# The last layer norm's gain and bias rows spread over the partitions by TensorE instead of by DMA

**Trace summary.** How to read it: one execution, slowest core, us unless ns; L and a number is a source line. 1 busy time by engine, 2 the same in 40 slices (tenths; PEclk the granted TensorE clock), 3 DMA queues, 4 the chain that set the end, 5 groups by cost and what they waited for, 6 DMA issues and landing times.

```text
span 1056.2 us, 12142 instructions
## 1 busy us (share of the span) xinstructions
PE 1019.8 (97%) x5116; PEld 448.6 (42%) x5116; DVE 228.7 (22%) x495; ACT 143.8 (14%) x348; POOL 30.6 (3%) x50
## 2 busy tenths in 40 slices
PE   8999999999999999999999999999999999999997
PEld 7888764333333333332333333333333333233332
DVE  5453652111111111111111112211111111111112
ACT  3312331111111111101110011111111111011102
POOL 1230100000000000000000000000000000000000
PEclk9999999999999999999999999999999999999999
DMA  9894889999999999999999999999999999999995
GB/s 314 274 412 191 267 314 357 432 426 436 431 429 430 433 432 431 431 434 432 431 431 434 431 429 430 431 433 430 431 428 434 432 432 429 434 426 426 428 419 238
DMA packets 40587, 426.21 MB, mean 404 GB/s; under 512 B 6986, under 2 KB 19411, under 8 KB 24036
## 3 DMA queue, kind: packets, MB, share of 16 engines
q1 hardware_dynamic: 38516, 424.12, 95.9%
q10 hardware_dynamic: 2032, 1.53, 0.6%
HBM read 424.59 MB, written 1.05 MB: 403 GB/s over the span
## 4 chain that ended last, share of the span: by engine, by line
PE 69%; DMA 29%; ACT 1%; DVE 0%; issue 0%; SPq 0%; POOL 0%; DVEq 0%; POOLq 0%; ACTq 0%
PE bank L1215 29%; DMA ring<-in_moe_w_up 18%; PE bank L1266 15%; DMA ring<-in_moe_w_gate 11%; PE bank L1195 4%; PE bank L1187 4%; PE bank L871 3%; PE bank L886 2%; PE bank L1061 2%; PE bank L1049 1%; PE bank L1003 1%; PE bank L1257 1%; PE bank L1135 1%; PE bank L964 1%; PE bank L1069 1%; PE bank L1235 1%
## 5 line engine op out<-in xcount | busy, mean ns | idle before, releaser
L1215 PE MATMUL bank<-ring,arena 128*64 128x512 f32 x1980 | 444.5, 601 | 24.5 <-DMA ring<-in_moe_w_up 20.7
L1215 PEld LDWEIGHTS bank<-ring,arena 128*64 128x64 f32 x1980 | 141.3, 138 | 297.3 <-issue 253.6
L1266 PE MATMUL bank<-ring,arena 128*64 128x512 f32 x1024 | 226.8, 595 | 1.5 <-issue 1.5
L1266 PEld LDWEIGHTS bank<-ring,arena 128*64 128x64 f32 x1024 | 71.5, 137 | 151.7 <-issue 150.1
L1663 DVE COPY arena<-bank 128x512 f32<-128x512 f32 x32 | 22.1, 692 | 326.1 <-PE bank L1266 326.1
L756 ACT ACTIVATE arena<-arena 128x512 f32<-128x512 f32 x32 | 20.1, 630 | 451.4 <-DVE arena L1650 451.4
L1195 PE MATMUL bank<-arena 64*128 64x512 f32 x256 | 72.0, 640 | 0.9 <-DVE arena L1663 0.9
L1187 PEld LDWEIGHTS bank<-arena 128*128 128x128 f32 x480 | 58.8, 196 | 22.8 <-issue 22.8
L1657 DVE TENSOR_SCALAR arena<-bank 128x512 f32<-128x512 f32 x32 | 22.1, 692 | 209.2 <-PE bank L1215 209.2
L767 ACT ACTIVATE arena<-bank 128x512 f32<-128x512 f32 x32 | 19.1, 597 | 336.3 <-PE bank L1257 336.3
L1187 PE MATMUL bank<-arena 128*128 128x128 f32 x480 | 64.5, 288 | 0.0
(11 more groups left out here) (281 smaller groups left out, 514.6 us busy)
## 6 DMA issues: line engine op xcount, KB each, us to landing
ring<-in_moe_w_down SPq DMA_DIRECT2D x25, 4096.0 KB, 28.3
ring<-in_moe_w_gate SPq DMA_DIRECT2D x24, 4096.0 KB, 24.7
ring<-in_moe_w_up SPq DMA_DIRECT2D x24, 4096.0 KB, 27.5
ring<-in_moe_w_down SPq DMA_DIRECT2D x10, 2048.0 KB, 16.6
ring<-in_moe_w_gate SPq DMA_DIRECT2D x9, 2048.0 KB, 21.4
ring<-in_moe_w_up SPq DMA_DIRECT2D x9, 2048.0 KB, 15.1
ring<-in_w_in SPq DMA_DIRECT2D x12, 1024.0 KB, 11.9
ring<-in_moe_w_gate SPq DMA_DIRECT2D x8, 1024.0 KB, 17.9
```

The costliest lines, as they stand in the source:

```text
L1215: ins = mm(b[h * SL:(h + 1) * SL, :], (xA[pp], xB)[q][:, k, par * SL:(par + 1) * SL], columns(unit_at(m, kt), h), start=False, stop=kt == ...
L1266: ins = mm(bank[6][h * SL:(h + 1) * SL, :], hidT[:, kt % 4, (kt // 4) * SL:(kt // 4 + 1) * SL], unit_at(2, kt)[:, h * 512:(h + 1) * 512], ...
```

**Timings so far.**

| what | value |
|---|---|
| time, median of 3 runs (lowest to highest) | 1058.4 us (1058.15 to 1058.66) |
| the profiled execution: its time / its span | 1057.99 us / 1056.2 us |
| TensorE matmul busy | 1019.8 us, 97% of the span |
| VectorE / ScalarE / GpSimd busy | 228.7 / 143.8 / 30.6 us |
| DMA | 426.21 MB, mean 404 GB/s; tenths 9 in nearly every slice |
| chain that ended last, by engine | PE 69%, DMA 29%, ACT 1% |

**Task.**

```
h = layer_norm(DEEPNORM_ALPHA * h + mix, ln1_g, ln1_b)
ff = moe_ffn(h, router_w, router_b, w_gate, w_up, b_gate, b_up, w_down, b_down)   # 32 experts, top 4
h = layer_norm(DEEPNORM_ALPHA * h + ff, ln2_g, ln2_b)                              # 256 x 1024
return h[:, N_META:]

def layer_norm(t, g, b):
    mu = mean(t, axis=-1); var = mean(square(t - mu), axis=-1)
    return (t - mu) * rsqrt(var + LN_EPS) * g + b
def clamped_swiglu(a, u):
    a = minimum(a, 7); u = clip(u, -7, 7)
    return a * sigmoid(1.702 * a) * (u + 1)
```

**Patch.** SyncE loads the two rows as rows, into one partition, in expert 18, and the two DMAs to 128 partitions are gone. In experts 30 and 31 TensorE, behind the transposes of the hidden values and ahead of the down product, multiplies a column of ones with one row each (two products of 512 columns into banks 5 and 7), and ScalarE copies both banks to `lnbc`. In the norm the second row's product is left standing in the banks, in place of the product that stood after the last scatter, and the identity products of `keep_clock` come ahead of the waits. VectorE makes tile 0's diagonal, between its two centred halves, and tile 1's variance plus epsilon; GpSimd keeps the two roots.

```diff
--- before.py
+++ after.py
@@ -159,6 +159,7 @@
         ones_b = cut(5184, P, dt=BF16)
         rwb = cut(2048, KT * NE)
         z2 = cut(19392, NT, D)
+        ln2_row = cut(3072, 2, D, parts=1)
 
         logT = cut(7296, NT, P)
         logit = cut(2560, NT, NE)
@@ -266,6 +267,7 @@
         scat = [sem(f"scat{t}") for t in range(NT)]
         var2, rstd2, fin = sem("var2"), sem("rstd2"), sem("fin")
         diag_ok, fin_ps, fin0 = sem("diag_ok"), sem("fin_ps"), sem("fin0")
+        ln2_row_ps, ln2_row_ok = row_ps, h1T_ok
 
         def linker(eng, s):
 
@@ -443,6 +445,8 @@
                     if isinstance(e, int) and (e, m) == (LATE, 0):
                         sp.wait_ge(u_ps, SPARED + 1)
                         sp.dma_start(gain, ln1_g).then_inc(ln1_in, 16)
+                        sp.dma_start(ln2_row[:, 0, :], ln2_g).then_inc(ln2_in, 16)
+                        sp.dma_start(ln2_row[:, 1, :], ln2_b).then_inc(ln2_in, 16)
             experts(0, "early")
             with sp.Fori(1, GAP) as it:
                 experts(it, "early")
@@ -450,9 +454,6 @@
             with sp.Fori(GAP + 1, ROUNDS - 1) as it:
                 experts(it, "late")
             experts(ROUNDS - 1, "late")
-            sp.wait_ge(u_ps, NE - UNROLL + 1)
-            sp.dma_start(lnbc[:, 0, :], ln2_g.broadcast_to([P, D])).then_inc(ln2_in, 16)
-            sp.dma_start(lnbc[:, 1, :], ln2_b.broadcast_to([P, D])).then_inc(ln2_in, 16)
 
             sp.wait_ge(list_ok, 1)
             nx = sp.value_load(xcount[0:1, 0:1], min_val=0, max_val=MAXX)
@@ -554,11 +555,9 @@
             ins.then_inc(rw_ok, 1)
 
             pool.wait_ge(var2, 1)
-            link(root(rstd[:, 0:1], vtmp[:, 0:1], P))
-            nc.gpsimd.tensor_scalar(diag[:, :], ident[:, :], rstd[:, 0:1], None, ALU.mult).then_inc(diag_ok, 1)
-            pool.wait_ge(ssq, 3)
-            link(nc.gpsimd.tensor_scalar(vtmp[:, 1:2], sso[:, 4:5], 1.0 / D, LN_EPS, ALU.mult, ALU.add))
-            root(rstd[:, 1:2], vtmp[:, 1:2], P).then_inc(rstd2, 1)
+            for t in range(NT):
+                pool.wait_ge(var2, t + 1)
+                root(rstd[:, t:t + 1], vtmp[:, t:t + 1], P).then_inc(rstd2, 1)
 
         @block.scalar
         def _(act):
@@ -751,7 +750,7 @@
                                                scale=gq[:, half, k:k + 1])
                 ins.then_inc(xT_ok, 1)
 
-            def tile(n, par, first, second, ahead, tail):
+            def tile(n, par, first, second, ahead, tail, norm_row=None):
                 act.wait_ge(a_ok, n + 1)
                 nc.scalar.activation(s_c, a_c, ACT.Sigmoid, scale=SALPHA).then_inc(sig_ok, 1)
                 if first:
@@ -767,6 +766,12 @@
                 nc.scalar.activation(hidT[:, :, :].rearrange("p c n -> p (c n)"), bank[4][:, :], ACT.Copy).then_inc(hidT_ok, 1)
                 if ahead is not None:
                     xT_evac(n + 2, par, bank[7], xB if par else xA[ahead], n + 1)
+                if norm_row is not None:
+
+                    act.wait_ge(ln2_row_ps, norm_row + 4)
+                    for h, b in enumerate((bank[5], bank[7])):
+                        ins = nc.scalar.activation(lnbc[:, norm_row, h * 512:(h + 1) * 512], b[:, :], ACT.Copy)
+                    ins.then_inc(ln2_row_ok, 1)
 
             xT_evac(0, 0, bank[7], xA[0], None, 2)
             xT_evac(1, 1, bank[6], xB, None)
@@ -776,7 +781,8 @@
                 for k in range(UNROLL):
                     tile(it * UNROLL + k, k % 2, False, False, 1 - k // 2, False)
             for k in range(UNROLL):
-                tile(NE - UNROLL + k, k % 2, False, False, 1 - k // 2 if k < UNROLL - 2 else None, False)
+                tile(NE - UNROLL + k, k % 2, False, False, 1 - k // 2 if k < UNROLL - 2 else None, False,
+                     k - (UNROLL - 2) if k >= UNROLL - 2 else None)
             act.wait_ge(list_ok, 1)
             nx = act.value_load(xcount[0:1, 0:1], min_val=0, max_val=MAXX)
             with act.If(nx > 0):
@@ -802,7 +808,7 @@
             nc.scalar.activation(sso[:, 4:5], sso[:, 2:3], ACT.Identity, bias=sso[:, 3:4]).then_inc(ssq, 1)
             for h in range(2):
                 act.wait_ge(fin_ps, h + 1)
-                nc.scalar.activation(z2[:, 0, h * 512:(h + 1) * 512], bank[4 + h][:, :], ACT.Copy).then_inc(fin0, 1)
+                nc.scalar.activation(z2[:, 0, h * 512:(h + 1) * 512], bank[(5, 7)[h]][:, :], ACT.Copy).then_inc(fin0, 1)
             act.wait_ge(fin0, 2)
             act.dma_start(out[0, 0:P, 512:D], z2[:, 0, 512:D]).then_inc(out_done, 16)
             act.wait_ge(out_done, 16 * 2 * NT)
@@ -1196,6 +1202,12 @@
                              start=isinstance(n, int) and n == 0, stop=False, skip_group_check=True)
                 ins.then_inc(scat[t], 1)
 
+            def norm_rows(r):
+
+                for h, b in enumerate((bank[5], bank[7])):
+                    ins = mm(b[:, :], ones[0:1, :], ln2_row[0:1, r, h * 512:(h + 1) * 512], start=True, stop=True)
+                return ins
+
             def tile(n, par, first, unit_at, arrived, pp, gathers, scatters, late=None):
 
                 def hidden(m, b, free, done):
@@ -1239,6 +1251,7 @@
                 last = isinstance(n, int) and n == NE - 1
                 if last:
                     scatter(n - 1, 0, 1 - par)
+                    pe.wait_ge(ln2_row_ok, 5)
                 hidden(1, bank[5], u_ok, u_ps)
                 if late is not None:
                     pe.wait_ge(cg_ok, late + 1)
@@ -1256,6 +1269,10 @@
                 for c in range(4):
                     ins = tr(bank[4][:, c * P:(c + 1) * P], row_group(u_c, c, 2), ident[:, :])
                 ins.then_inc(hidT_ps, 1)
+                if isinstance(n, int) and NE - 2 <= n < NE:
+
+                    pe.wait_ge(ln2_in, 32)
+                    norm_rows(n - (NE - 2)).then_inc(ln2_row_ps, 1)
                 if scatters and not last:
                     scatter(n - 1, 1, 1 - par)
                 pe.wait_ge(selGT_ok, n + 1)
@@ -1347,15 +1364,15 @@
                     tile(i + NE, 0, False, lambda u, r: slot(u)[:, r, :], arrived, 0, None, False)
                     for t in range(NT):
                         scatter(i + NE, t, 0)
-
-            pe.wait_ge(ln2_in, 32)
-            for h in range(2):
-                mm(bank[4 + h][:, :], ones[0:1, :], lnbc[0:1, 1, h * 512:(h + 1) * 512], start=True, stop=False)
-            keep_clock(bank[7], 5)
+                norm_rows(1)
+
+            keep_clock(bank[6], 5)
+            pe.wait_ge(ln2_row_ok, 6)
             pe.wait_ge(diag_ok, 1)
             for h in range(2):
                 pe.wait_ge(cen, 2 * NT + h + 1)
-                mm(bank[4 + h][:, :], diag[:, :], z2[:, 0, h * 512:(h + 1) * 512], start=False, stop=True).then_inc(fin_ps, 1)
+                mm(bank[(5, 7)[h]][:, :], diag[:, :], z2[:, 0, h * 512:(h + 1) * 512], start=False, stop=True,
+                   skip_group_check=True).then_inc(fin_ps, 1)
 
         @block.vector
         def _(dve):
@@ -1714,7 +1731,7 @@
                     weigh(i + NE, e, 0, j)
                     tile(i + NE, 0, False, None, None)
 
-            dve.wait_ge(ln2_in, 32)
+            dve.wait_ge(ln2_row_ok, 6)
 
             def centred(t, h, mean, op):
                 at = slice(h * 512, (h + 1) * 512)
@@ -1726,14 +1743,18 @@
             link(ins)
             link(nc.vector.bn_aggr(mv[:, 0, :], stats[:, 0:2, :]))
             ts(vtmp[:, 0:1], mv[:, 0, 1:2], LN_EPS, None, ALU.add).then_inc(var2, 1)
-            for h in range(2):
-                centred(0, h, mv[:, 0, 0:1], ALU.subtract).then_inc(cen, 1)
+            centred(0, 0, mv[:, 0, 0:1], ALU.subtract).then_inc(cen, 1)
+            dve.wait_ge(rstd2, 1)
+            ts(diag[:, :], ident[:, :], rstd[:, 0:1], None, ALU.mult).then_inc(diag_ok, 1)
+            centred(0, 1, mv[:, 0, 0:1], ALU.subtract).then_inc(cen, 1)
             dve.wait_ge(nmean_ok, 2)
             dve.wait_ge(scat[1], nx + NE)
             for h in range(2):
                 ins = centred(1, h, nmean[:, 0:1], ALU.add)
             link(ins)
-            dve.wait_ge(rstd2, 1)
+            dve.wait_ge(ssq, 3)
+            ts(vtmp[:, 1:2], sso[:, 4:5], 1.0 / D, LN_EPS, ALU.mult, ALU.add).then_inc(var2, 1)
+            dve.wait_ge(rstd2, 2)
             for h in range(2):
                 at = slice(h * 512, (h + 1) * 512)
                 stt(z2[:, 1, at], z2[:, 1, at], rstd[:, 1:2], lnbc[:, 1, at], ALU.mult, ALU.add).then_inc(fin, 1)
```

**Effect.** The edit hardly moved the run time (+0.26%).

| kernel | median, us | runs, lowest to highest | ratio to before, 95% interval |
|---|---|---|---|
| before, beside it | 1058.39 | 11, 1057.93 to 1059.32 | |
| after | 1061.33 | 11, 1060.05 to 1063.39 | 1.0026 [1.0018, 1.0034] |

What follows compares the result with a forecast made beforehand. The weight stream was taken to set the pace until the last up product, then a serial chain. Expert 30 nothing, expert 31 plus 1.0, norm plus 0.3, stores minus 0.3: plus 1.0 us, 1059.4 us, between 1058.3 and 1060.5.

Steps and rivals of the forecast that it cites:

- the durations of the spread: Two products spreading one row: 1.98 us by the same form at the tail, about 1.75 us until the next product can start.
- the waits for weights take up the spread in expert 30: Expert 30's spread delays TensorE by about 1.75 us; expert 31's waits for weights absorb it, so it costs nothing.
- the slack: TensorE's spare time in the last expert: 1.19 us ahead of a weight load twice, usually 0.28, so some 1.8 us.
- the spread in expert 31 pushes the down product by 1.0 us: In expert 31 the spread fills the 0.73 us wait for hidden values; the rest, 1.0 us, delays the down product.
- the norm costs 0.3 us at the last two passes: In the final norm, VectorE's diagonal and added sum delay the last two passes by 0.3 us.
- the stores give 0.3 us back: At the end, tile 0's stores start some 0.6 us sooner relative to the rest, easing tile 1's: minus 0.3 us.
- The diagonal: On VectorE in the norm, estimated at 0.29 us from 0.15 us for one column and 0.68 us for 512.
- The way to slower: Expert 30's spread isn't taken up by the waits either; its 1.75 us come on top, 1061.1 us; slower 11%.
- the forecast plus of 1.0 us: Whole kernel: the sum of all terms over the kernel before, giving 1059.4 us, no change by the 0.2% bound.

**Why the prediction was wrong.**

Forecast were 1059.4 us, between 1058.3 and 1060.5, no change by the bound of 0.2%; measured were 1061.33 us, 2.94 us and a ratio of 1.0026 over before.

- **The main cause.** The two spreads, of the gain's row in expert 30 and of the bias's row in expert 31, cost the time, and most of all the one in expert 30, which was forecast to be free: alone it cost 2.70 us. The larger part of what each costs alone is TensorE's clock. A spread multiplies one row of one partition; behind it the granted clock fell from 1.00 to 0.50 (1.2 GHz), with no idle time of TensorE between the spread and the fall, and the down product behind took up to 8.78 us in place of 7.09. With the same products on 128 rows the clock held, and the price of the spread in expert 30 alone went from 2.70 to 0.72 us, of that in expert 31 alone from 1.66 to 0.37 us (this second pair is within each other's noise; its traces tell it). The clock fell behind three of the four one-row spreads profiled, behind none of the four with 128 rows, and in none of the six passes through expert 30 or 31 without a spread. The prediction took the durations of the spread from a row at the full clock and had no term for what it does to the work behind it.
- **That the waits for weights take up the spread in expert 30, so that it costs nothing.** This is the step that failed. In the changed kernel's trace the spread and the slow clock behind it delayed TensorE by 3.55 us (1.91, where 1.75 was forecast, and 1.64), and the waits of expert 31 gave back 1.25 us: 2.30 us net in place of nothing. Two errors stand in it. The clock is one. The other is the slack, taken as 1.8 us from the idle time ahead of two weight loads (1.19 us each, less 0.28). Weight loads run ahead of their products, and a gap of theirs is no gap of the products, which show 0.31 us of idle time where the loads show 1.19. In the trace before, the gate product of expert 31 took 7.49 us from its start to the next operation and the up product 7.69, where each takes 6.96 in the trace after, without waits, so the slack was 1.26 us. Even at full clock 0.65 us of 1.91 would have stayed, and with that spread alone on 128 rows the kernel took 0.72 us more, though this is within its noise (-0.4 to 1.5 us).
- **That the spread in expert 31 pushes the down product by 1.0 us.** Right where the clock held: 1.11 us in the changed kernel's trace. With this spread alone in the kernel the clock fell behind it, and the down product took 1.69 us longer on top.
- **That the norm costs 0.3 us at the last two passes, and the stores give 0.3 us back.** The norm's part is right, 0.21 us. The stores' part is right by the span, 0.47 us, but the device time shows hardly any of it: 0.4 us more lay outside the span, a term that the prediction didn't have. The diagonal took 0.29 us on VectorE, as estimated from a line through two other sizes.
- **The way to slower.** It was named as the first spread's 1.75 us on top, 1061.1 us, with a chance of 11%. The time is near that, the way is another: the waits did take up 1.25 us, and the clock added 1.64. That the number came near is luck.

The sum by the two traces: 0.25 us of later weights, plus 3.55 in expert 30, minus 1.25 of waits, plus 1.11 in expert 31, plus 0.21 in the norm, minus 0.47 at the stores, 3.4 us of span, and 0.4 us outside it, 3.8 us of device time. The medians differ by less, 2.94 us. With both spreads on 128 rows the kernel took 1060.50 us, 1.94 us over before, so in the medians the clock is some 1.0 us of the 2.94; the two intervals overlap (0.6 to 2.6 us and 1.9 to 3.6 us over before), so this share is an estimate. What remains of the 1.94 beyond the forecast plus of 1.0 us is about the 0.65 us of slack that wasn't there and the 0.31 us outside the span. The two parts alone (2.70 and 1.66) add up to more than the whole: in the changed kernel's trace the clock fell once, behind the first spread, and not behind the second.

Open: why the second spread of the changed kernel brought no fall, and whether it is the count of rows or the numbers in them that decides. Also open is what takes the time outside the span; it is in the two kernels that have the whole change, and in none with one row's spread alone. Also open is how much of the weights' lateness in expert 30 is the change's: in all six traces with a spread they came 0.25 to 1.03 us later than in the one profiled run of before, which at 1057.99 us lies below its kernel's median. The norm's part of the change was read from the trace and not run by itself.

**What to carry to other kernels.**

A product of one row is no cheap way to spread a row in the middle of a serial stretch of TensorE: it takes the time of a full one (1.98 us against 1.88 with 128 rows), and here the work behind three of four such spreads ran at half clock. Before counting on slack, take it from the matmuls' own pace over the whole stretch, not from gaps ahead of weight loads. And when work is moved from an idle queue onto the engine that is 97% busy, ask for every microsecond which wait takes it: here 1.25 us in expert 31 and 0.73 us ahead of its down product, for two spreads of 1.91 us.

**What the runs showed of the hardware.**

The granted clock of TensorE fell from 1.00 to 0.50 with the engine busy right up to the fall: in the changed kernel behind two products of one row by 512 columns. The last gap ahead of it is the 0.52 us before the transposes, which stands in the same place where the clock held. With 128 rows in the same places it held, in three traces. The kernel before has falls as well, four of them in the weight stream behind waits for weights, as here; the columns are the stretch, its length, PE's busy time with the count, the granted clock, the DMA's share and GB/s:

```profile
911.00:914.00 3.00, 1.36 (x8) 1.00 1.07 459
914.00:915.00 1.00, 0.73 (x4) 0.94 0.91 393
915.00:918.00 3.00, 3.00 (x8) 0.50 1.01 437
```

There TensorE was busy for 1.36 of 3.00 us ahead of the fall, in the changed kernel for 3.00 of 3.00 in the fall and 2.00 of 2.00 ahead of it. The page "TensorE: Matmul & The Clock Gate" of the Trainium skill, in its section "What's actually happening", says that the clock goes by how busy the engine has been of late, and gives 1.2 and 2.4 GHz as its two levels. The levels and the fall behind a wait agree with these traces; the fall behind the one-row products does not, if busy is what the profile's busy time counts, and there the measurement decides.

One more place bears on the rows. Early in the stream, in all seven kernels, TensorE makes four products of 32 rows by 512 columns in some 3.7 us, right behind a down product and with no idle time between. In three of the seven traces the clock fell behind them and in four it held. One of the three is that of expert 30's spread with 128 rows:

```profile
261.22 3.70 PE L1188 MATMUL bank<-arena 32*128 32x512 f32 x8
```

```profile
261.00:265.00 4.00, 4.00 (x12) 1.00 1.03 438
265.00:268.00 3.00, 3.00 (x10) 0.59 0.99 426
```

So the one-row spread isn't the only work of few rows behind which a busy TensorE lost its clock.

A fall behind a one-row product isn't certain: behind the second spread of the changed kernel the clock stayed at 1.00. Its eleven runs part by their mean clock: the five at 0.992 took 1060.05 to 1061.01 us, the six at 0.987 to 0.990 took 1061.33 to 1063.39. The ten with both spreads on 128 rows, at 0.990 to 0.992, took 1059.64 to 1061.36. That fits a fall that comes in some executions and not in others, but only the profiled run of each kernel shows where its clock fell.
